# The odd layer's recurrence in pairs of chunks, 128 tokens per product

### Which function is being tuned?

```python
def chunk_state_scan(kc, vc, bc, s0, keep_starts):
    b_last = bc[:, :, -1]
    k_dec = kc * jnp.exp(b_last[:, :, None] - bc)
    ds = jnp.einsum('bnchk,bnchv->bnhkv', k_dec, vc)
    decay = jnp.exp(b_last)
    def step(s, inp):
        d, dsn = inp
        return d[..., None] * s + dsn, (s if keep_starts else None)
    ...

def hgrn2_chunk_scan(q, k, v, logf, s0):
    ...
    bc = jnp.cumsum(_chunks(logf), axis=2)
    s_fin, starts = chunk_state_scan(kc, vc, bc, s0, True)
    q_dec = qc * jnp.exp(bc)
    k_inv = kc * jnp.exp(-bc)
    inter = jnp.einsum('bnchk,bnhkv->bnchv', q_dec, starts)
    scores = jnp.einsum('bnchk,bnshk->bnhcs', q_dec, k_inv)
    scores = jnp.where(mask, scores, 0.0)
    intra = jnp.einsum('bnhcs,bnshv->bnchv', scores, vc)
    o = (inter + intra).reshape(q.shape[0], q.shape[1], HG_HEADS, HG_DV)
    return o, s_fin
```

### What does the change do?

A head's latent tokens go in two pairs of chunks (128 tokens each) instead of four chunks, with decays in a pair taken from its middle; the context's 256 tokens become one state by one continuous scan and two accumulated products. Per head and direction there are three transposes in place of four, three state products of 128 tokens in place of seven of 64, two score blocks of 128x128 in place of four of 64x64, two products for each kind of output in place of four, and two scalings and one addition in place of one copy and six state steps. The mask becomes 128 wide. The decays and keys are made in new shapes and another order.

```diff
@@ -316,11 +315,13 @@
...
-        self.DEC = self.sb("DEC", [128, 16], F32, at + 1.625)
+        self.DEC = self.sb("DEC", [128, 4], F32, at + 1.625)
+        self.TS = self.sb("TS", [128, 2, 4], F32, at + 1.65625)
...
+        self.hgm = self.sb("hgm", [128, 2, 128], I32, at + 4)
...
@@ -418,13 +419,12 @@
...
-        self.ST = self.sb("hST", [128, 2, 4, 128], F32, F + 20)
-        self.SC = self.sb("hSC", [128, 2, 2, 64], F32, F + 24)
+        self.ST = self.sb("hST", [128, 2, 2, 128], F32, F + 20)
+        self.SC = self.sb("hSC", [128, 2, 2, 128], F32, F + 22)
...
-        self.B16 = self.hB[:, :, :].rearrange("p h (n c) -> p (h n) c", c=64)
-        self.A16 = self.hA[:, :, :].rearrange("p h (n c) -> p (h n) c", c=64)
+        self.BL = [self.hB[:, h, 0:T].rearrange("p (n c) -> p n c", c=64) for h in range(2)]
@@ -469,11 +469,8 @@
     def oms(self, d, k):
         return self.LB[:, 32 + 16 * d + k:33 + 16 * d + k]
 
-    def ds(self, n):
-        return self.PS[5 + n % 2][:, 128 * (n // 2):128 * (n // 2) + 128]
-
-
-ORDER = ([4, 5, 6, 7, 0, 1, 2, 3], [7, 6, 5, 4, 3, 2, 1, 0])
+    def ds(self, h, n):
+        return self.PS[5 + h][:, 128 * n:128 * n + 128]
 
 
 class Engine:
@@ -602,7 +599,8 @@
     e.wait_ge(S("cc"), 8)
     e.dma_start(m.CX2[:, :, :], ctx).then_inc(S("ld_cx"), 16)
     e.wait_ge(S("mm"), plan.by["ev0"].done)
-    e.dma_start(m.hgm[:, :], A["hgm"]).then_inc(S("ld_hgm"), 16)
+    e.wait_ge(S("ada_mul"), plan.steps[-1].count)
+    e.dma_start(m.hgm[:, :, :], A["hgm"].rearrange("p (d c) -> p d c", d=2)).then_inc(S("ld_hgm"), 16)
     e.wait_ge(S("gt_st"), 16)
     for w in range(2):
         e.dma_start(m.gb_f[:, w, :], m.gain_row(0, w).to_broadcast([128, D])).then_inc(S("ld_gbf"), 16)
@@ -882,6 +880,8 @@
         else:
             steps = (9 if n else 10, 2 if d else 3, 2, 2, 3)
 
+        first = d
+
         def turn(h):
             e.wait_ge(S("kd"), n + 1)
             if h:
@@ -890,9 +890,9 @@
                 e.wait_ge(S("scm"), 2 * n)
             elif j:
                 e.wait_ge(S("og"), j)
-            for i in range(4):
-                t = e.transpose(PS[4][:, i * 128:i * 128 + 128], m.hA[:, h, i * 128:i * 128 + 128], m.ident)
-            t.then_inc(S("tr"), 1)
+            for i in range(2):
+                e.transpose(PS[4][:, i * 128:i * 128 + 128], m.hA[:, h, T + i * 128:T + i * 128 + 128], m.ident)
+            e.transpose(PS[4][:, 256:384], m.KI[:, h, first * 128:first * 128 + 128], m.ident).then_inc(S("tr"), 1)
 
         def states(h):
             x = 2 * n + h
@@ -900,19 +900,18 @@
             G = self.plan.by[f"v{j}"]
             e.wait_ge(S(f"set{G.s}"), G.freed)
             e.wait_ge(S("qd"), n + 1)
-            e.wait_ge(S("ki"), n + 1)
             if x:
                 e.wait_ge(S("ss"), x)
             else:
                 e.wait_ge(S("gt_c"), 2)
-            for c in ORDER[d][:7]:
-                r = 64 * (c % 2)
-                e.matmul(m.ds(c), m.KD[r:r + 64, h, c // 2, :], m.hV[r:r + 64, c // 2, h * 128:h * 128 + 128],
-                         start=True, stop=True, skip_group_check=True)
-            for c in range(4):
-                r, k, x = 64 * (c % 2), 64 * (c // 2), slice(64 * c, 64 * c + 64)
-                t = e.matmul(PS[4][r:r + 64, k:k + 64], m.KI[:, h, x], m.QD[:, h, x],
-                             start=True, stop=True, skip_group_check=True)
+            v = slice(h * 128, h * 128 + 128)
+            for i in range(2):
+                e.matmul(m.ds(h, 0), m.KD[:, h, i, :], m.hV[:, 2 + i, v], start=i == 0, stop=i == 1,
+                         skip_group_check=True)
+            e.matmul(m.ds(h, 1), m.KD[:, h, 2, :], m.hV[:, first, v], start=True, stop=True, skip_group_check=True)
+            for p in range(2):
+                c = slice(128 * p, 128 * p + 128)
+                t = e.matmul(PS[4][:, c], m.KI[:, h, c], m.QD[:, h, c], start=True, stop=True, skip_group_check=True)
             t.then_inc(S("stm"), 1)
 
         def outputs(h):
@@ -920,14 +919,11 @@
             e.wait_ge(S("ss"), x + 1)
             if d == 0 and h == 0 and j:
                 e.wait_ge(S("ot"), j)
-            for c in range(4):
-                r, k = 64 * (c % 2), 256 * h + 128 * (c // 2)
-                e.matmul(PS[7][r:r + 64, k:k + 128], m.QD[:, h, c * 64:c * 64 + 64], m.ST[:, h, c, :],
-                         start=d == 0 and h == 0 and c < 2, stop=False, skip_group_check=True)
-            for c in range(4):
-                r, k = 64 * (c % 2), 256 * h + 128 * (c // 2)
-                t = e.matmul(PS[7][r:r + 64, k:k + 128], m.SC[r:r + 64, h, c // 2, :],
-                             m.hV[r:r + 64, c // 2, h * 128:h * 128 + 128],
+            for p in range(2):
+                o = PS[7][:, 256 * h + 128 * p:256 * h + 128 * p + 128]
+                e.matmul(o, m.QD[:, h, 128 * p:128 * p + 128], m.ST[:, h, p ^ first, :],
+                         start=d == 0 and h == 0 and p == 0, stop=False, skip_group_check=True)
+                t = e.matmul(o, m.SC[:, h, p, :], m.hV[:, p, h * 128:h * 128 + 128],
                              start=False, stop=d == 1, skip_group_check=True)
             t.then_inc(S("om"), 1)
 
@@ -1287,11 +1283,11 @@
         if n:
             e.wait_ge(S("om"), 2 * n)
             e.wait_ge(S("ss"), 2 * n)
-        last = 0 if d else 63
-        e.activation(m.DEC[:, 0:16], m.B16[:, :, last], ACT.Exp)
         e.activation(m.KI[:, :, :], m.hB[:, :, 0:T], ACT.Exp, scale=-1.0)
+        e.activation(m.hA[:, :, T:2 * T], m.hA[:, :, T:2 * T], ACT.Exp)
         e.activation(m.QD[:, :, :], m.hB[:, :, 0:T], ACT.Exp)
-        e.activation(m.hA[:, :, :], m.hA[:, :, :], ACT.Exp).then_inc(S("ex"), 1)
+        e.activation(m.DEC[:, :].rearrange("p (h n) -> p h n", h=2), m.TS[:, :, 2 * d:2 * d + 2],
+                     ACT.Exp).then_inc(S("ex"), 1)
         yield
         yield
         yield
@@ -1300,7 +1296,7 @@
         def turn(h):
             x = 2 * n + h
             e.wait_ge(S("tr"), x + 1)
-            e.activation(m.hB[:, h, :], m.PS[4][:, :], ACT.Copy).then_inc(S("kdT"), 1)
+            e.activation(m.hB[:, h, 0:384], m.PS[4][:, 0:384], ACT.Copy).then_inc(S("kdT"), 1)
 
         turn(0)
         yield
@@ -1607,7 +1603,7 @@
         e.wait_ge(S("mm"), G.done)
         if n:
             e.wait_ge(S("tr"), 2 * n)
-            e.wait_ge(S("ki"), n)
+            e.wait_ge(S("kd"), n)
         for i in range(2):
             e.activation(m.hC[:, i, :], PS[G.base + i][:, :], ACT.Sigmoid, scale=-1.0)
             a = e.activation(m.hA[:, i, :], PS[G.base + i][:, :], ACT.Sigmoid)
@@ -1911,31 +1907,36 @@
             e.wait_ge(S("stm"), 2 * n)
         for h in range(2):
             e.wait_ge(S("ln"), 2 * n + h + 1)
-            if d == 0:
-                t = e.tensor_tensor_scan(B[:, h, :], m.rst, A[:, h, :], 0.0, ALU.mult, ALU.add)
-            else:
-                t = e.tensor_tensor_scan(B[:, h, ::-1], m.rst, A[:, h, ::-1], 0.0, ALU.mult, ALU.add)
+            lat, ctx = (slice(T - 1, None, -1), slice(T, 2 * T)) if d else (slice(0, T), slice(2 * T - 1, T - 1, -1))
+            e.tensor_tensor_scan(B[:, h, lat], m.rst[:, 0:T], A[:, h, lat], 0.0, ALU.mult, ALU.add)
+            t = e.tensor_tensor_scan(B[:, h, ctx], m.rst[:, T:2 * T], A[:, h, ctx], 0.0, ALU.mult, ALU.add)
         t.then_inc(S("scan"), 1)
         e.wait_ge(S("scan"), n + 1)
-        e.tensor_tensor(m.A16, m.B16[:, :, last:last + 1].to_broadcast([128, 16, 64]), m.B16,
-                        ALU.subtract).then_inc(S("dl"), 1)
+        for h in range(2):
+            t = e.tensor_copy(m.TS[:, h, :], m.BL[h][:, :, last])
+        t.then_inc(S("ts"), 1)
+        e.tensor_tensor(A[:, :, T:2 * T], B[:, :, T:2 * T], A[:, :, T:2 * T], ALU.subtract)
+        e.wait_ge(S("ts"), n + 1)
+        for h in range(2):
+            x = m.BL[h][:, d:4:2, :]
+            e.tensor_tensor(x, x, m.TS[:, h, d:4:2].unsqueeze(2).to_broadcast([128, 2, 64]), ALU.subtract)
+        w = m.TS[:, :, 1 + d:2 + d]
+        e.tensor_tensor(w, m.TS[:, :, 1:2], m.TS[:, :, 2:3], ALU.add).then_inc(S("dl"), 1)
         yield
         yield
         e.wait_ge(S("ex"), n + 1)
+        for h in range(2):
+            e.scalar_tensor_tensor(m.KI[:, h, :], C[:, h, 0:T], m.oms(d, 2 * j + h), m.KI[:, h, :],
+                                   ALU.mult, ALU.mult)
+            t = e.scalar_tensor_tensor(A[:, h, T:2 * T], C[:, h, T:2 * T], m.oms(d, 2 * j + h), A[:, h, T:2 * T],
+                                       ALU.mult, ALU.mult)
+        t.then_inc(S("kd"), 1)
         G = self.plan.by[f"q{j}"]
         e.wait_ge(S(f"set{G.s}"), G.freed)
-        for h in range(2):
-            t = e.scalar_tensor_tensor(A[:, h, :], C[:, h, :], m.oms(d, 2 * j + h), A[:, h, :], ALU.mult, ALU.mult)
-        t.then_inc(S("kd"), 1)
         e.tensor_tensor(m.QD[:, :, :], m.hQ[:, :, :], m.QD[:, :, :], ALU.mult).then_inc(S("qd"), 1)
         yield
-        for h in range(2):
```

(33 more changed lines are left out.)

### Where does the old version spend its time?

How to read it: one execution, slowest core, us unless ns; L and a number is a source line. 1 busy time by engine, 2 the same in 40 slices (tenths; PEclk the granted TensorE clock), 3 DMA queues, 4 the chain that set the end, 5 groups by cost and what they waited for, 6 DMA issues and landing times.

```text
span 3223.4 us, 43531 instructions
## 1 busy us (share of the span) xinstructions
PE 3148.3 (98%) x18038; PEld 2705.7 (84%) x18038; DVE 1982.6 (62%) x2447; ACT 1430.7 (44%) x2032; POOL 34.9 (1%) x30
## 2 busy tenths in 40 slices
PE   7999999989999999999999999999999999999998
PEld 7988887878888888868788878788888888889886
DVE  6666677788888887766666554332744445444454
ACT  5444455465555544446222222232744444545353
POOL 0000003000000000000000000000000000000000
PEclk9999999999999999999999999999999999999999
DMA  7777666756667677865555555243323323333343
GB/s 244 235 240 227 201 209 200 248 175 218 218 214 225 221 256 257 269 217 158 175 182 179 160 197 178 92 151 98 102 90 99 105 92 105 105 101 102 99 141 120
DMA packets 369508, 556.60 MB, mean 173 GB/s; under 512 B 16880, under 2 KB 239088, under 8 KB 368160
## 3 DMA queue, kind: packets, MB, share of 16 engines
q1 hardware_dynamic: 366784, 540.08, 52.3%
q0 software_dynamic: 2240, 13.04, 1.1%
q10 hardware_dynamic: 288, 0.70, 0.1%
HBM read 551.53 MB, written 2.23 MB: 172 GB/s over the span
## 4 chain that ended last, share of the span: by engine, by line
PE 92%; DVE 3%; ACT 2%; DMA 1%; issue 1%; DVEq 0%; SPq 0%; ACTq 0%
PE ps L695 87%; PE ps L910 1%; DVE wlo L1663 1%; ACT whi L1110 1%; PE ps L925 1%; PE ps L929 1%; PE ps L765 0%; PE ps L894 0%; PE ps L870 0%; DMA CX<-in_ctx 0%; DVE acc L1680 0%; PE ps L914 0%; PE ps L730 0%; DVE HCl L1752 0%; DMA gb_c<-in_g_ffn_post 0%
## 5 line engine op out<-in xcount | busy, mean ns | idle before, releaser
L1663 DVE TENSOR_TENSOR wlo<-raw,whi 128x1024 fp32r<-128x1024 f32 x819 | 1000.2, 1226 | 851.5 <-ACT whi L1110 849.5
L1110 ACT ACTIVATE whi<-raw 128x1024 fp32r<-128x1024 f32 x824 | 865.3, 1057 | 1127.9 <-PE ps L695 1117.7
L695 PE MATMUL ps<-HCh,whi 128*128 128x512 f32 (+1 forms) x1664 | 469.3, 363 | 0.0
L695 PE MATMUL ps<-HCh,wlo 128*128 128x512 f32 (+1 forms) x1664 | 460.1, 358 | 0.0
L695 PE MATMUL ps<-HCl,whi 128*128 128x512 f32 (+1 forms) x1664 | 459.3, 357 | 0.0
L695 PE MATMUL ps<-V,whi 128*128 128x512 f32 x1408 | 444.2, 397 | 0.9 <-DVE V L1754 0.9
L1680 DVE SCALAR_TENSOR_TENSOR acc<-raw_ada,S,acc 128x1024 f32<-128x1024 f32 x330 | 420.6, 1285 | 18.0 <-DMA raw_ada<-in_ada_w 17.8
L695 PEld LDWEIGHTS ps<-HCh,wlo 128*128 128x128 f32 x1664 | 297.4, 190 | 45.9
L695 PEld LDWEIGHTS ps<-HCl,whi 128*128 128x128 f32 x1664 | 297.3, 190 | 46.0
L695 PEld LDWEIGHTS ps<-HCh,whi 128*128 128x128 f32 x1664 | 293.4, 190 | 49.4 <-issue 7.7
L695 PEld LDWEIGHTS ps<-V,wlo 128*128 128x128 f32 x1408 | 264.8, 188 | 62.6
(11 more groups left out here) (309 smaller groups left out, 3441.7 us busy)
## 6 DMA issues: line engine op xcount, KB each, us to landing
raw_ada<-in_ada_w SPq DMA_DIRECT2D x192, 512.0 KB, 5.0
raw<-in_w_up SPq DMA_DIRECT2D x176, 512.0 KB, 4.6
raw<-in_w_in SPq DMA_DIRECT2D x160, 512.0 KB, 4.0
raw<-in_od_w_in SPq DMA_DIRECT2D x160, 512.0 KB, 3.6
raw<-in_ev_w_in SPq DMA_DIRECT2D x96, 512.0 KB, 4.4
raw<-in_w_down SPq DMA_DIRECT2D x88, 512.0 KB, 5.2
raw<-in_w_out SPq DMA_DIRECT2D x32, 512.0 KB, 4.5
raw<-in_w_ple_gate SPq DMA_DIRECT2D x32, 512.0 KB, 4.3
```

Source lines behind the costliest of these rows:

```text
L695: mm = e.matmul(o, a, b, start=first and t == 0, stop=last, skip_group_check=True)
L1110: e.activation(m.whi[ch.i % SPLIT][:, 0:n], m.raw[ch.slot][:, 0:n], ACT.Copy).then_inc(S("hi"), 1)
L1663: e.tensor_tensor(m.wlo[ch.i % SPLIT][:, 0:n], m.raw[ch.slot][:, 0:n], m.whi[ch.i % SPLIT][:, 0:n].bitcast(F32), ALU.subtract).then_inc(S( ...
```

### How fast was the old version?

| what | before |
|---|---|
| median of three runs | 3225.66 us (3224.72 to 3225.94) |
| profiled execution: time, span | 3225.16 us, 3223.4 us |
| TensorE matmul busy | 3148.3 us, 98% of the span |
| VectorE busy | 1982.6 us, 62% |
| ScalarE busy | 1430.7 us, 44% |
| granted TensorE clock, mean | 0.994 |
| chain that ended last, share of TensorE | 92% |
| TensorE's waits, 2340 to 3223 us (odd layer): all five | 2.9 + 2.4 + 2.4 + 1.1 + 0.3 us |

### What was predicted before the run?

The prediction took TensorE, 98% busy, to bound the kernel: near 0.85 us saved per head and direction, 32 times, makes 27 us, with 1 us or so of waiting given back. It forecast 3199 us, range 3193 to 3207 us.

### Did it help?

New time over old: 0.9887, so faster.

| what | before | after |
|---|---|---|
| median, first comparison | 3225.19 us | 3187.24 us (3185.80 to 3189.57) |
| ratio, with its interval | | 0.9887 (0.9875 to 0.9898) |
| medians of a later comparison on one chip | 3222.28 us | 3187.11 us, ratio 0.9891 (0.9877 to 0.9906) |
| profiled execution: time, span | 3225.16, 3223.4 us | 3189.57, 3187.8 us |

The account below looks back on a forecast made before the run.

Parts of the forecast that it names:

- TensorE bounds the odd layer, and what is saved on VectorE is off the path: Odd layer: TensorE, 98% busy over the whole run, almost never waits there, so VectorE and ScalarE savings do not count.
- Three transposes and nine whole products, 2.15 us in place of 3.0 us per head, 27 us in all: TensorE's recurrence: 18 records where there were 38, saving near 0.85 us per head and direction, 32 times.
- That start to start is all that a piece costs: TensorE's recurrence: pieces priced by their own spans, 0.35 us and 2.64 us before, with no term for edges around them.
- The pieces of 64 already overlap in part, or it would be more: TensorE's recurrence before: 64-row and 64-column pieces partly overlap, given as what keeps the saving to 27 us.
- The longer chain up to the transposes costs about 1 us of waiting: VectorE ahead of the transposes: some 0.6 us later against 1.2 us of slack, so 1 us or so of waiting in all.
- No gain from waits: Odd layer: TensorE almost never waits for VectorE or ScalarE, so the sum held no saving from shorter waits.

### Why the gain was larger than forecast

**The main cause of the measured gain is that TensorE no longer changes the shape of its products**, the rows by columns of its array that a product takes. It makes about 28 of the 35 to 38 us. Before, the recurrence went through four shapes in each direction (128x128 of the weight products, 128x64, 64x64 and 64x128), with 11 changes; after, every product is 128x128. A change costs 0.15 to 0.17 us. Splitting each of the nine products per head and direction of the kernel after into two of 64 columns puts back 6 changes per direction and cost 15.5 us, 0.16 us each; splitting only five of them, so that shapes alternate, puts back 12 changes and cost 31 us, 0.16 us each; on the kernel before, another order of the same products with one change less shortened the piece that makes one head's outputs and the next head's states from 2.64 to 2.48 us. So 11 changes in 16 directions are 28 us, and one transpose less per head and direction, 0.11 us each, is 3.5 us; together 31.5 us of the 32.7 us by which TensorE's pieces of the recurrence, with the edges to the weight products around them, got shorter between the two traces.

The Trainium skill states in TensorEngine Tiling (Array Packing), Key Properties, that a change of tiling mode, not of the tile alone, drains TensorE; the traces here agree in that a change of shape costs, 0.15 to 0.17 us. Its table under Theoretical Speedup gives up to 2 times for a dimension of at most 64; the trace agrees inside a run of one shape, where two halves of 64 columns took the 0.22 us of one whole product.

Point by point:

- *TensorE bounds the odd layer, and what is saved on VectorE is off the path.* Right but for the first direction (last point). With 33 us of VectorE's work put back ahead of the last state, the kernel took 3187.8 us where it takes 3187.1 us.
- *Three transposes and nine whole products, 2.15 us in place of 3.0 us per head, 27 us in all.* Right as far as it went: from the start of each piece to the start of what follows, the traces give 27.4 us. The number holds because both sides were priced from rows; fewer records is not the reason, as the next points show.
- *That start to start is all that a piece costs.* This step failed: the term was too small. TensorE also lost 0.09 us ahead of each piece of 64 and 0.02 us behind it, which the timeline shows one row further up (four records of a weight product take 0.57 us ahead of such a piece and 0.48 us elsewhere). Three pieces in 16 directions are 5.3 us, and the term that was forecast at 27 us is 32.7 us.
- *The pieces of 64 already overlap in part, or it would be more.* Wrong as a reason. Halves of 64 columns overlap fully, 0.22 us for the two as for one whole product. For the mixed shapes of the kernel before this is worked out and not run: the piece of 2.64 us with its edges of 0.11 us, less five changes at 0.16 us, is 1.95 us beside 1.93 us of nine whole products. The time went into the changes.
- *The longer chain up to the transposes costs about 1 us of waiting.* It cost nothing: TensorE's one wait for the keys is 1.1 us before and after. The key products take 1.67 us in place of 1.41 (four at a pitch of 0.40, 2594.43 to 2596.1, before 2606.62 to 2608.03), but start 2.85 us ahead of the transposes where they started 2.59 us ahead.
- *No gain from waits.* This step failed too: the sum had none, but TensorE's wait for the states in the first direction fell from 2.9 to 1.3 us. In the profiled run of before the clock was lower behind it (mean 0.72 from 2378 to 2390 us, and 1.00 after), and the outputs and 18 weight products there took 2.5 us more than at the full clock.

The sum that fits the traces is 32.7 us of pieces and edges, 1.6 us of the wait and 2.5 us of the lower clock behind it: 36.8 us. It lies between the 35.2 us (3222.28 to 3187.11) of the comparison on one chip and the 38.0 us of the first one, whose interval is 33 to 40 us. How often the kernel before has the lower clock at this place is not known, and with the order of its products changed it was shorter there (mean 0.86 over 12 us); without it the sum is 34.3 us. The before of the first comparison was also 3 us slower (3225.2 us); stretches at a lower clock elsewhere, which differ from run to run, may be the reason. That is argued, not shown. With the first direction's states cut short, the kernel before took 2.9 us less (0 to 6), beside 4.2 us in its profiled run: 1.7 us of wait and 2.5 us of clock.

### What carries over to other kernels?

On a TensorE that is always busy, count the changes of product shape and not only the products: a change cost 0.16 us here, three quarters of a whole fp32 product of 128x128x128 (0.22 us). Small products in a run of one shape cost here what whole ones cost, and two changes on top; where shapes alternated, the changes cost far more. Order the products so that equal shapes stand together, and price a piece from the product ahead of it to the product behind it, not from its own first start. A chain on another engine that is halved gives nothing where its end already lies ahead of TensorE's next step; look for the one place where it does not (here the first direction, 1.6 us).

### What did the runs show of the hardware?

- Two fp32 products of 64 columns into the two halves of the output's partitions took the time of one whole product (pitch 0.22 us for a pair), as long as no other shape stood between them; a change between shapes cost 0.15 to 0.17 us, part of it ahead of the first small product (0.09 us) and the most of it inside the piece.
- With alternating shapes, splitting five products of each head and direction in two cost twice what splitting all nine cost (31 and 15.5 us).
- Behind a wait of 2.9 us TensorE ran at a lower clock: eight records took 1.12 us in place of 0.66 us, with a mean granted clock of 0.72 over the 12 us from 2378 us on, a mixture of 2.4 and 1.2 GHz. A wait of 2.3 us at the same place was not followed by it, but one of 1.3 us was, in the run with alternating shapes (mean 0.86 from 2376 to 2388 us).
